# A two-layer encoder step on one core: another order of DMA requests, modulation chunks in pairs, a fifth place for weight tiles and a regrouped opening

## The chip, the cores and the metric

The kernel runs on one core of a Trainium2 chip. The metric is device time in microseconds, the median over several executions; a profiled execution gives the trace.

## The reference, cut to what matters

A trunk of two layers over 2048 prompt tokens and 32 sample tokens, 1024 channels, all fp32. Layer 0 is a pooling mixer, layer 1 a sliding-window attention with 4 key/value groups.

```python
for i in range(DEPTH):                                   # DEPTH = 2
    shift, scale, gate = modulation(c, ada_w[i], ada_b[i])   # silu(c) @ w + b, split in 3
    h = rms_norm(x, norm_g[i]) * (1 + scale[:, None]) + shift[:, None]
    if i % 2 == 0:
        u, gate_path = jnp.split(h @ w_in, 2, axis=-1)
        pooled, st = multiscale_pool(u, hist, hist_pos)      # window means, 4 channel groups
        z = einsum('btgc,gcd->btgd', pooled, w_grp) * pool_scale
        y = (z * silu(gate_path)) @ w_out
    else:
        q, k, v, gate_path = split(h @ w_in)
        o = softmax with sinks and distance penalty over the window
        y = (o * silu(gate_path)) @ w_out
    x = x + gate[:, None] * y
return rms_norm(x, final_g), ...                          # and the new caches
```

The shift is constant over tokens, so `h @ w` is computed from the scaled rows, and the contribution of the shift comes from two extra columns beside them (below: shift columns).

## The kernel before, in words

**Tiling.** The tokens are worked in four parts of 512; part 0 also has the 32 sample tokens and so 544 columns, which it takes in two blocks of 272. First the pooling layer runs for the four parts (`Schedule.pool`), then the attention layer (`Schedule.attention`). Every product is made from fp32 values split into a high and a low half, with three matmuls (high by high, low by high, high by low) per 128 rows of depth. A *unit* is 128 output channels by one block: eight depths, 24 matmuls (line 921). A *weight tile* serves a unit: `pin` 0 to 7 (the u path) and 8 to 15 (the gate path), `grp` 0 to 3 (z), `pout` 0 to 7, and in attention the kv, q, gate tiles and `aout` 0 to 7. A pool part has four groups; group g takes u0, u1 (`pin` 2g, 2g+1), gate0, gate1 and the two z units of `grp` g.

**The ring.** Tiles lie in RING = 4 places, tile j in place j % 4. On its first use a tile is loaded raw, split by ScalarE (high half, line 1525) and GpSimd (low half, line 1785) and stored to DRAM in halves (`keep_tile`, lines 765 and 766). Later uses fetch the two halves, 512 KB each (`fetch_tile`, lines 779 and 780), after the last unit of the tile that held the place. 24 attention tiles are prepared ahead in pool parts 1 to 3 with two places of their own (`fore_raw`, `fore_hi`): FL loads one raw (lines 737 to 748), FW splits it, FS stores the halves (lines 840 and 841). The fore tile i+2 takes the place of tile i, so FL of i+2 waits until FS of i has landed (`fore_kept`).

**The modulation.** Six vectors, each from eight *chunks* of `ada_w` (512 KB, `load_ada`, line 792). A step ADA multiplies one chunk on TensorE (line 952, 8 matmuls of 256 columns in the trace); after eight, ScalarE copies the row (MR, line 1538), TensorE turns it (MT, line 964) and VectorE adds the bias (line 1222). Vector 0 (scale) and 1 (shift) are made in the opening with LANDING = 4 landing places, and the shift vector also makes the shift columns (SH, lines 1237 and 1238). Vectors 2 to 5 are made one per pool part, with CHUNKS = 3 places: chunk i+2 is requested at the step ADA i, as soon as chunk i-1, which held its place, is used.

**The order.** `Schedule` writes one list of steps, and every engine walks it and runs its own share. All DMAs are issued by SyncE's sequencer (SP), so a step on which SP waits delays every DMA behind it. In the opening of before, chunks and x tiles alternate; each x tile is transposed on TensorE (XT, line 977), copied and squared on ScalarE (XS, line 1570), and the eight HS steps make the split halves of h (lines 1584 on ScalarE, 1265 on VectorE). Then come MT of vector 1, SH, and the units of `pin` 0, both blocks; the norm factor (NA, NB) is made between.

In the pool parts the ADA steps stand singly, and each FL directly behind an FS:

```python
            i = EARLY // 3 * (p - 1) + n
            self.steps.append(("FS", i))
            if i + FORE < EARLY:
                self.steps.append(("FL", i + FORE))
...
                if g < 2:
                    self.ada(1)
                elif g == 2 and i:
                    self.ada(1)
```

At the end of an attention part the tiles `aout` 0 to 3 fill the ring while the last scores are worked on. Their units for depths 0 to 6 run early; depth 7 waits for the last group's y. `aout` 4 is fetched after the last unit of `aout` 0, whose place it takes.

Of the kernel before, what the change touches and what calls it, by code (L numbers as in the profile page):

```python
# [44 lines left out]
LANDING = 4  # L45
# [34 lines left out]
class Schedule:  # L80
# [10 lines left out]
    def __init__(self):  # L91
        self.tiles, self.units, self.items, self.steps = [], [], [], []
        self.last_unit = {}
# [23 lines left out]
        load_after = {self.last_unit[j - RING]: j for j in range(RING, len(self.tiles))}  # L117
        steps, self.steps = self.steps, []
        for st in steps:
            self.steps.append(st)  # L120
            if st[0] == "U" and st[3] == KT and st[1] in load_after:
                self.steps.append(("WL", load_after[st[1]]))
# [19 lines left out]
    def group(self, p, j, kind, **more):  # L142

        made = []
        for b, (c0, w) in enumerate(self.blocks(p)):
            u = len(self.units)
            if kind == "out" and more["layer"] and len(self.opened) in self.extra_banks(p):
                bank = len(self.opened)
            else:
                bank = self.rotation  # L150
                self.rotation = (self.rotation + 1) % 3
            if kind == "out" and more["layer"]:
                self.opened.append(u)
            self.units.append(dict(u=u, s=self.stage, p=p, j=j, kind=kind, b=b, c0=c0, w=w, bank=bank, prev=self.last_in.get(bank), **more))
            self.last_in[bank] = u
            made.append(u)
        self.last_unit[j] = made[-1]
        return made
# [41 lines left out]
    def pool(self, p):  # L200
        s = self.steps
        n_tok = TILES + (p == 0)
        if p == 0:
            for t in range(2):
                s.append(("XL", p, t))
            for i in range(self.first):
                self.ada()
                if i == 1:
                    s.append(("HC",))
                if i == KT + 1:  # L210
                    s.append(("MT", 0))
                if i % 2 == 0 and i // 2 - 1 in range(n_tok):
                    t = i // 2 - 1
                    s.append(("XT", p, t))
                    s.append(("XS", p, t))
                    if t + 2 < n_tok:
                        s.append(("XL", p, t + 2))
                if i >= self.first - 4:
                    for k in range(2):
                        s.append(("HS", 0, 2 * (i - self.first + 4) + k))  # L220
            self.split_to(AHEAD - 1)
            s.append(("MT", 1))
            s.append(("SH", 0))
        opening = [0]
        pending = []

        def emit(us):

            for u in us:
                self.project(u)  # L230
                e = [("E1", u)]
                opening[0] += 1
                if p == 0 and opening[0] == 1:
                    s.append(("NA", 0, 0))
                    pending.extend(e)
                    continue
                if p == 0 and opening[0] == 2:
                    s.append(("NB", 0))
                    s.extend(pending)
                if p and opening[0] == 1:  # L240
                    s.append(("NA", p - 1, 1))
                s.extend(e)
# [4 lines left out]
        for g in range(GROUPS):  # L247
            for i in range(2):
                emit(self.group(p, self.tile(("pin", 2 * g + i)), "u", n=2 * g + i, g=g, i=i))
# [11 lines left out]
            for i in range(2):  # L261
# [176 lines left out]
def trunk_kernel(nc, I, O):  # L438
# [3 lines left out]
    with ExitStack() as ctx:  # L442
# [12 lines left out]
        h_all_lo = sb("h_all_lo", [P, KT, SHIFT + COLS], F32R)  # L455
        y_hi, y_lo = sb("y_hi", [P, KT, COLS], F32R), sb("y_lo", [P, KT, COLS], F32R)
# [5 lines left out]
        x_in = x_odd[:, 0:4, :].rearrange("p (a b) c -> p a (b c)", a=2)  # L462
        x_spare = x_odd[:, 4:8, :].rearrange("p (a b) c -> p a (b c)", a=2)
# [45 lines left out]
        hist_rows, mod_rows = bias_flat[0:HIST - 1, :], bias_flat[:, 0:512]  # L509

        offsets = kv_t[:, 0:2 * WINDOW]
        landing = [x_spare[:, 0, :], x_spare[:, 1, :], work[:, 0, :], work[:, 1, :]] + [chunks[:, i, :] for i in range(CHUNKS)]
# [8 lines left out]
        mod_bank = [ps_u[0][:, :], ps_u[2][:, :]] + [ps_s[:, m % 2, :] for m in range(2, 6)]  # L521
# [13 lines left out]
        w_fetched = [sem(f"w_fetched{i}") for i in range(RING)]  # L535
# [3 lines left out]
        x_loaded = [sem("x_loaded0"), sem("x_loaded1")]  # L539
# [131 lines left out]
        def x_row(p, t):  # L671

            return x_in if p == 0 else work
# [1220 lines left out]
```

## Time and profile before

| what | value |
|---|---|
| median of 3 runs | 1662.85 us (1662.70 to 1666.46) |
| the profiled execution | 1663.97 us, span of its trace 1662.2 us |
| mean granted TensorE clock in it | 0.983 |
| TensorE matmul busy | 1572.7 us, 95% of the span |
| VectorE, ScalarE, GpSimd busy | 826.7, 729.9, 421.6 us |
| DMA | 342.10 MB, mean 206 GB/s |

The profile's page gives the shares of the engines, a chain of waits that ended last, and groups of instructions. With one engine at 95%, the views to read are those of where that engine was idle or slow: the waits of TensorE, the granted clock by stretch, and the waits of SP, which issues the transfers.

### The profile page before, as it was taken

The page shows a single profiled execution, that of the slowest core. Times are in us where ns is not written, and L with a number is a line of the kernel's source. Part 1 is how long each engine was busy: PE and PEld are TensorE (multiplying, and loading weights), DVE is VectorE, ACT ScalarE, POOL GpSimd, SP SyncE. Part 2 cuts the span into 40 slices and gives each one's busy share as a digit, 9 for nine tenths or more (in the row PEclk, how much of TensorE's full clock was granted, in tenths as well). Part 3 has the DMA queues.
Part 4 walks back from the last instruction along what each step waited for, and adds up shares of the span by engine and source line. Part 5 has one row for each costly group of instructions (what it writes and reads, how often), then busy time and mean ns, then how long its engine had stood idle before and what let it go on. Part 6 is the DMA issues. An engine that isn't in the chain of part 4 may idle for free.

```text
span 1662.2 us, 28381 instructions
## 1 busy us (share of the span) xinstructions
PE 1572.7 (95%) x9355; PEld 1319.7 (79%) x9355; DVE 826.7 (50%) x2154; ACT 729.9 (44%) x1618; POOL 421.6 (25%) x403
## 2 busy tenths in 40 slices
PE   5899999989999999999889899999899998999997
PEld 2899987777777877888888798888788887888876
DVE  2556335323434344336666634666346664366651
ACT  3444433223232333235555454656436664456642
POOL 0342421112111211112222241333213333123332
PEclk9899999999999999999999999999999999999998
DMA  8787788886888778962222275334463334643313
GB/s 286 267 291 262 265 302 289 299 318 229 281 325 286 272 278 289 335 242 103 103 104 102 102 256 188 142 129 153 151 203 128 128 137 167 211 149 129 131 67 135
DMA packets 174519, 342.10 MB, mean 206 GB/s; under 512 B 22127, under 2 KB 89023, under 8 KB 174126
## 3 DMA queue, kind: packets, MB, share of 16 engines
q1 hardware_dynamic: 174382, 340.29, 58.4%
q8 instruction: 84, 1.38, 0.3%
q14 instruction: 53, 0.43, 0.1%
HBM read 266.13 MB, written 74.31 MB: 205 GB/s over the span
## 4 chain that ended last, share of the span: by engine, by line
PE 75%; DMA 7%; DVE 6%; ACT 4%; issue 3%; SPq 2%; POOL 1%; POOLq 0%; DVEq 0%; ACTq 0%
PE ps_u L921 59%; DMA w_lo_kept<-fore_raw 4%; PE ps_o L1153 4%; PE ps_s L1107 3%; PE ps_t L1126 3%; ACT work L1726 1%; DMA work<-in_x_prompt_dram 1%; DVE work L1453 1%; PE ps_s L921 1%; ACT ps_u L1625 1%; PE ps_s L952 1%; DMA chunks<-in_ada_w_dram 1%; DMA w_raw<-in_pool_w_out_dram 1%; PE ps_t L1166 1%; DVE ps_u L1308 1%
## 5 line engine op out<-in xcount | busy, mean ns | idle before, releaser
L921 PE MATMUL ps_u<-h_all_hi,w_hi 128*128 128x512 f32 (+2 forms) x1440 | 520.4, 361 | 11.9 <-DVE h_all_lo L1238 4.4
L921 PE MATMUL ps_u<-h_all_lo,w_hi 128*128 128x512 f32 (+2 forms) x1440 | 511.2, 355 | 0.0
L921 PE MATMUL ps_u<-h_all_hi,w_lo 128*128 128x512 f32 (+2 forms) x1440 | 510.8, 355 | 0.0
L921 PEld LDWEIGHTS ps_u<-h_all_hi,w_hi 128*128 128x128 f32 x1440 | 274.2, 190 | 66.5 <-issue 22.7
L921 PEld LDWEIGHTS ps_u<-h_all_hi,w_lo 128*128 128x128 f32 x1440 | 274.1, 190 | 36.9
L921 PEld LDWEIGHTS ps_u<-h_all_lo,w_hi 128*128 128x128 f32 x1440 | 274.1, 190 | 34.5
L1308 DVE TENSOR_TENSOR ps_u<-ps_u,rstd_b 128x512 f32<-128x512 f32 (+1 forms) x180 | 107.1, 596 | 274.4 <-PE ps_u L921 266.9
L921 PE MATMUL ps_u<-y_hi,w_hi 128*128 128x512 f32 (+1 forms) x600 | 218.4, 364 | 16.0 <-issue 10.6
L1866 POOL TENSOR_TENSOR work<-work,recip 128x512 f32<-128x512 f32 (+2 forms) x136 | 132.9, 997 | 360.3 <-DVE recip L1470 360.3
L921 PE MATMUL ps_u<-y_hi,w_lo 128*128 128x512 f32 (+1 forms) x600 | 213.2, 355 | 0.0
L921 PE MATMUL ps_u<-y_lo,w_hi 128*128 128x512 f32 (+1 forms) x600 | 212.6, 354 | 0.0
L1726 ACT ACTIVATE work<-work,neg_max 128x256 f32<-128x256 f32 (+1 forms) x272 | 132.1, 487 | 109.1 <-DVE sink_arg L1461 109.1
L1625 ACT ACTIVATE ps_u<-ps_u,wb 128x272 f32<-128x272 f32 (+1 forms) x144 | 73.2, 521 | 160.1 <-DVE ps_u L1308 159.5
L921 PEld LDWEIGHTS ps_u<-y_hi,w_hi 128*128 128x128 f32 x600 | 114.2, 190 | 36.8 <-issue 20.3
L921 PEld LDWEIGHTS ps_u<-y_lo,w_hi 128*128 128x128 f32 x600 | 114.3, 190 | 16.4 <-issue 1.4
L921 PEld LDWEIGHTS ps_u<-y_hi,w_lo 128*128 128x128 f32 x600 | 113.7, 189 | 16.1
L1792 POOL TENSOR_TENSOR fore_raw<-fore_raw,fore_hi 128x1024 fp32r<-128x1024 f32 x24 | 57.5, 2397 | 252.0 <-ACT fore_hi L1529 252.0
L1785 POOL TENSOR_TENSOR w_lo<-w_raw,w_hi 128x1024 fp32r<-128x1024 f32 (+1 forms) x32 | 72.3, 2262 | 145.6 <-ACT w_hi L1525 145.6
L1453 DVE CUSTOM_DVE_ANT_0 work<-ps_s,bias 128x256 f32<-128x256 f32 (+1 forms) x272 | 95.7, 407 | 1.4
L1817 POOL TENSOR_TENSOR acc<-acc,sq 128x512 f32<-128x512 f32 (+1 forms) x48 | 62.7, 1307 | 130.3 <-ACT sq L1667 130.3
L1845 POOL TENSOR_TENSOR y_lo<-acc,y_hi 128x256 fp32r<-128x256 f32 (+1 forms) x72 | 49.2, 684 | 182.2 <-ACT y_hi L1752 182.2
L1625 ACT ACTIVATE work<-ps_u,wb 128x512 f32<-128x512 f32 (+3 forms) x48 | 25.4, 549 | 136.4 <-DVE ps_u L1308 136.4
(210 smaller groups left out, 2237.1 us busy)
## 6 DMA issues: line engine op xcount, KB each, us to landing
w_hi<-w_hi_kept SPq DMA_DIRECT2D x180, 512.0 KB, 4.1
w_lo<-w_lo_kept SPq DMA_DIRECT2D x180, 512.0 KB, 5.2
chunks<-in_ada_w_dram SPq DMA_DIRECT2D x32, 512.0 KB, 6.1
w_hi_kept<-w_hi SPq DMA_DIRECT2D x28, 512.0 KB, 3.3
w_lo_kept<-w_lo SPq DMA_DIRECT2D x28, 512.0 KB, 4.4
w_hi_kept<-fore_hi SPq DMA_DIRECT2D x24, 512.0 KB, 9.1
w_lo_kept<-fore_raw SPq DMA_DIRECT2D x24, 512.0 KB, 10.0
w_raw<-in_pool_w_in_dram SPq DMA_DIRECT2D x16, 512.0 KB, 5.9
```

Source lines behind the costliest of these rows:

```text
L921: last = nc.tensor.matmul(out, w, x, start=(i == 0), stop=(i == n - 1))
L1107: last = nc.tensor.matmul(score_block(it, at + e, k0), q_st[half, q, c0:c0 + P], k[half, d, kc], start=(i == 0), stop=(i == 2))
L1126: last = nc.tensor.transpose(t_flat[:, o:o + P], work[:, a % 2, at * 256 + kt * P:at * 256 + (kt + 1) * P], ident[:, :])
L1153: last = nc.tensor.matmul(ps_o[:, n * 256:n * 256 + 256], v_st[:, d, t + kt, :], pt[:, o:o + 256], start=(i == 0), stop=(i == 2 * len(kts) ...
L1308: V.tensor_tensor(bank[:, 0:w], bank[:, 0:w], rstd_b[:, c0:c0 + w], ALU.mult).then_inc(scaled, 1)
L1453: last = V.tensor_tensor_reduce(out=out, in0=src, in1=b, scale=HEAD_DIM ** -0.5, scalar=LOWEST, op0=ALU.add, op1=ALU.max, accum_out=row_ma ...
L1625: last = A(dst, src, ACT.Identity, bias=wb[:, u["n"], v:v + 1])
L1726: A(x, x, ACT.Exp, bias=neg_max[r, d, at:at + 1], accum_out=row_sum[r, d, at:at + 1])
L1785: G.tensor_tensor(w_lo[:, j % RING, 0:width[j]], w_raw[:, j % RING, 0:width[j]], w_hi[:, j % RING, 0:width[j]].bitcast(F32), ALU.subtract) ...
L1792: G.tensor_tensor(raw.bitcast(F32R), raw, fore_hi[:, i % FORE, :].bitcast(F32), ALU.subtract).then_inc(fore_lo_ready, 1)
L1817: G.tensor_tensor(acc[:, 0:w], acc[:, 0:w], sq[:, 0:w], ALU.add).then_inc(acc_ready, 1)
L1866: last = G.tensor_tensor(x, x, recip[r, d, 2 * n:2 * n + 2].unsqueeze(2).to_broadcast([r.stop - r.start, 2, w]), ALU.mult)
```

## The change

It has five parts.

1. **Opening.** Eight landing places instead of four (a region `opening` that lies over memory of later stages), and five places for the x rows. SP requests the eight chunks of vector 0, then all four x tiles and the sample rows, then weight tiles 0 and 1, the eight chunks of vector 1 (each when its place is free), tiles 2 and 3, the constants, and chunks 16 and 17. On TensorE the eight ADA steps come first, then the transposes with MT of vector 0 among them, then block 1 of `pin` 0 and of `pin` 1, which need no shift columns, with four ADA steps behind each; then MT of vector 1 and block 0 of both. The eviction of the two early units waits for their block 0.
2. **Chunks in pairs.** In groups 0 and 1 of every pool part two ADA steps stand after u1 and two after gate0, in place of eight single ones in groups 0 to 2.
3. **FL later.** FL of a fore tile stands after gate0's step, or after the z units, instead of directly behind the FS before it.
4. **Fifth place.** `aout` 3 goes to a place of its own, `q_st`, fetched after the last scores of the part; the ring skips it.
5. **Fewer waits on TensorE.** Waits on h, y and on a tile's halves stand only at the first unit of a stage or tile.

```diff
-LANDING = 4
+LANDING = 8
...
+        for j, t in enumerate(self.tiles):
+            n = RING
+            if t != ("aout", 3):
+                n, at = at, (at + 1) % RING
+            self.slot.append(n)
+            self.before.append(held.get(n))
+            held[n] = j
...
+        for j, t in enumerate(self.tiles):
+            if t == ("aout", 3):
+                p = self.units[self.last_unit[j]]["p"]
+                load_after[("S", max(x["a"] for x in self.items if x["p"] == p))] = j
...
     def early_out(self, p, n):
 
         if p:
-            i = EARLY // 3 * (p - 1) + n
-            self.steps.append(("FS", i))
-            if i + FORE < EARLY:
-                self.steps.append(("FL", i + FORE))
+            self.steps.append(("FS", EARLY // 3 * (p - 1) + n))
+
+    def early_next(self, p, n):
+
+        i = EARLY // 3 * (p - 1) + n + FORE
+        if p and i < EARLY:
+            self.steps.append(("FL", i))
...
+            self.ada(KT)
+            for t in range(n_tok):
+                s.extend([("XT", 0, t), ("XS", 0, t)])
+                if t == 1:
+                    s.append(("MT", 0))
...
+            late = [self.unit(0, tiles[i], "u", 1, n=i, g=0, i=i) for i in range(2)]
+            for i in range(2):
+                s.append(("U", late[i], 0, KT))
+                if i == 0:
+                    s.append(("NB", 0))
+                self.ada(KT // 2)
+            s.extend([("MT", 1), ("SH", 0), ("HC",)])
+            opened = [[self.unit(0, tiles[i], "u", 0, n=i, g=0, i=i)] for i in range(2)]
...
-                if g < 2:
-                    self.ada(1)
-                elif g == 2 and i:
-                    self.ada(1)
+                if g < 2 and i:
+                    self.ada(2)
...
                 if i == 0:
+                    self.early_next(p, 2 * g)
                     self.early(p, 2 * g + 1)
                     s.extend(late + [("PQ", p, g, 1)])
                     late = []
-                    if g < 3:
-                        self.ada(1)
-                    else:
+                    if g < 2:
+                        self.ada(2)
+                    elif g == 3:
...
+            self.early_next(p, 2 * g + 1)
...
-            for i in range(LANDING):
+            for i in range(KT):
                 load_ada(i)
+            for t in range(TILES):
+                sp.dma_start(x_row(0, t), I["x_prompt"][0, t * P:(t + 1) * P, :]).then_inc(x_first[t], 16)
...
+                if slot == RING:
+                    p = units[sched.last_unit[j]]["p"]
+                    sp.wait_ge(s_ready, sum(1 for x in items if x["p"] <= p))
...
-                    else:
-                        pe.wait_ge(w_fetched[j % RING], 32 * fetches(j))
+                    elif sched.first_unit[j] == u["u"] and k_from == 0:
+                        pe.wait_ge(w_fetched[slot_of[j]], 32 * fetches(j))
```

How the order moves is shown at three places.

**First place: SP in group 0 of pool part 1**, from the fetch after u1 on (`w_hi` and `w_lo` from `_kept` are fetches, `w_hi_kept<-fore_hi` the stores of FS, `fore_raw` the load FL, `chunks` a request for an ADA chunk; `unit_done` is TensorE's count of finished units). Before:

```order
L779 DMA w_hi<-w_hi_kept 128x1024 [waits w_kept1,unit_done]
L780 DMA w_lo<-w_lo_kept 128x1024
L840 DMA w_hi_kept<-fore_hi 128x1024 [waits fore_lo_ready,fore_hi_ready]
L841 DMA w_lo_kept<-fore_raw 128x1024
L744 DMA fore_raw<-in_attn_w_in_dram 128x8x128 [waits fore_kept0]
L792 DMA chunks<-in_ada_w_dram 128x2x512 [waits ada_done]
L779 DMA w_hi<-w_hi_kept 128x1024 [waits w_kept2,unit_done]
```

And now:

```order
L812 DMA w_hi<-w_hi_kept 128x1024 [waits w_kept1,unit_done]
L813 DMA w_lo<-w_lo_kept 128x1024
L879 DMA w_hi_kept<-fore_hi 128x1024 [waits fore_lo_ready,fore_hi_ready]
L880 DMA w_lo_kept<-fore_raw 128x1024
L825 DMA chunks<-in_ada_w_dram 128x2x512 [waits ada_done] x2
L812 DMA w_hi<-w_hi_kept 128x1024 [waits w_kept2,unit_done]
L813 DMA w_lo<-w_lo_kept 128x1024
L773 DMA fore_raw<-in_attn_w_in_dram 128x8x128 [waits fore_kept0]
```

The load that waits for the store has moved behind the next fetch, and two chunks are now requested directly behind the store.

**Second place: SP at the end of an attention part**, where `x_even<-x_mid` is the load of the residual. Before:

```order
L779 DMA w_hi<-w_hi_kept 128x1024 [waits fore_kept1,unit_done]
L780 DMA w_lo<-w_lo_kept 128x1024
L855 DMA x_even<-x_mid 128x4x512 [waits y_stored2,y_stored1,y_stored3,y_stored0,mid_stored0]
L855 DMA x_even<-x_mid 128x4x512
L779 DMA w_hi<-w_hi_kept 128x1024 [waits w_kept0,unit_done]
```

And now:

```order
L812 DMA w_hi<-w_hi_kept 128x1024 [waits w_kept3,unit_done]
L813 DMA w_lo<-w_lo_kept 128x1024
L894 DMA x_even<-x_mid 128x4x512 [waits y_stored2,y_stored1,y_stored3,y_stored0,mid_stored0]
L894 DMA x_even<-x_mid 128x4x512
L812 DMA q_st<-w_hi_kept 128x1024 [waits fore_kept1,s_ready]
L813 DMA q_st<-w_lo_kept 128x1024
L812 DMA w_hi<-w_hi_kept 128x1024 [waits w_kept0,unit_done]
```

The fetch into `q_st` waits for the part's scores (`s_ready`) and not for a unit; the fetch of `aout` 4 has moved ahead of the residual's load and takes the place that `aout` 3 had (the row that waits for `w_kept3`).

**Third place: TensorE in the opening**, from the last transposes on. Before, the modulation row of vector 1 is complete before any unit:

```order
L977 MATMUL ps_s<-ident,x_odd 128x32 [waits x_put_act,x_loaded0]
L977 MATMUL ps_s<-ident,x_odd 128x32 x7
L952 MATMUL ps_u<-work,c_wide 32x256 [waits ada_loaded3]
L952 MATMUL ps_u<-work,c_wide 32x256 x3
L952 MATMUL ps_u<-x_odd,c_wide 32x256 [waits ada_loaded0]
...
L964 MATMUL ps_o<-pick,bias 128x2 [waits mod_rows_ready]
```

And now the first of the two early units follows the transposes, and chunks of vector 1 follow it:

```order
L1013 MATMUL ps_s<-ident,silu_g 128x32 [waits x_put_act,x_first4]
L1013 MATMUL ps_s<-ident,silu_g 128x32 x7
L957 MATMUL ps_u<-h_all_hi,w_hi 128x272 [waits h_hi_ready,w_lo_ready,h_lo_ready,w_hi_ready,mod_ready]
L957 MATMUL ps_u<-h_all_lo,w_hi 128x272
...
L988 MATMUL ps_o<-opening,c_wide 32x256 [waits ada_loaded4]
L988 MATMUL ps_o<-opening,c_wide 32x256 x3
...
L1000 MATMUL ps_o<-pick,bias 128x2 [waits mod_rows_ready]
```

The unit waits for h, its tile's halves and vector 0, and no longer for vector 1.

## Rows read from the trace of the kernel before

**Rows 1.** The page, busy time of TensorE: matmul, then weight loads.

```profile
PE 1572.7 (95%) x9355; PEld 1319.7 (79%) x9355; DVE 826.7 (50%) x2154; ACT 729.9 (44%) x1618; POOL 421.6 (25%) x403
```

**Rows 2.** Waits of TensorE: line, what it waited for, us in total, times, longest.

```profile
PE ps_u L921 <- issue: 15.0, 8, 3.8
PE ps_u L921 <- POOL y_lo L1845: 5.3, 4, 1.6
PE ps_s L977 <- DMA work<-in_x_prompt_dram: 4.5, 3, 2.1
PE ps_u L921 <- DVE h_all_lo L1238: 4.4, 1, 4.4
PE ps_s L952 <- DMA chunks<-in_ada_w_dram: 4.4, 3, 1.9
PE ps_u L921 <- ACT ps_u L1625: 2.5, 2, 1.5
```

**Rows 3.** Waits of SP, which issues every DMA; columns as in rows 2.

```profile
SPq L744 <- DMA w_lo_kept<-fore_raw: 144.2, 15, 10.7
```

**Rows 4.** Timeline, first matmuls after idle time, attention: start, us, what [idle].

```profile
1187.02 0.77 PE L921 MATMUL ps_u<-y_hi,w_hi 128*128 128x512 f32 x1 [3.81 <-issue]
...
1405.97 0.47 PE L921 MATMUL ps_u<-y_hi,w_hi 128*128 128x512 f32 x1 [2.87 <-issue]
...
1622.32 0.47 PE L921 MATMUL ps_u<-y_hi,w_hi 128*128 128x512 f32 x1 [2.89 <-issue]
```

**Rows 5.** Stretches: us, busy by engine (instructions), then granted clock, DMA share, GB/s.

```profile
1186.00:1192.80 6.80, 5.78 (x14) 4.56 (x15) 1.42 (x2) 3.38 (x6) 2.55 (x2) 0.50 1.02 416
1401.00:1407.00 6.00, 3.13 (x15) 2.25 (x14) 2.84 (x4) 4.06 (x6) 2.82 (x3) 1.00 0.80 295
```

**Rows 6.** Chain of waits, pieces with line 921: start us, us, what.

```profile
508.35 8.16 PE ps_u L921 x24
...
1187.02 19.57 PE ps_u L921 x72
...
1405.97 16.95 PE ps_u L921 x72
```

**Rows 7.** Timeline of TensorE, pool part 2 and the opening, units and ADA.

```profile
414.86 0.50 PE L921 MATMUL ps_u<-h_all_hi,w_hi 128*128 128x512 f32 x1
...
421.18 0.50 PE L921 MATMUL ps_u<-h_all_hi,w_hi 128*128 128x512 f32 x1
```

**Rows 8.** Chain of waits, the opening up to gate0 of group 0.

```profile
37.17 4.43 ACT h_all_hi L1584 x11
...
47.24 2.27 DVE h_all_lo L1238
...
49.86 7.61 PE ps_u L921 x48
...
58.48 0.57 PE ps_s L952 x8
59.04 6.33 PE ps_u L921 x48
...
65.94 6.28 PE ps_u L921 x48
```

**Rows 9.** Timeline of SP, part 1, group 0: start us, us, what it issues.

```profile
268.71 0.38 SPq L744 DMA_DIRECT2D fore_raw<-in_attn_w_in_dram  x1
...
271.40 0.74 SPq L792 DMA_DIRECT2D chunks<-in_ada_w_dram  x1
...
273.64 0.43 SPq L841 DMA_DIRECT2D w_lo_kept<-fore_raw  x1
```

**Rows 10.** Instructions on the tile of chunks, 260 to 300 us: issue to landing.

```profile
DMA to landing us min/median/max: 6.6/6.9/8.3
```

**Rows 11.** Chain of waits, 260 to 345 us: a store of FS, to its landing.

```profile
273.64 10.16 DMA w_lo_kept<-fore_raw
```

**Rows 12.** DMA of the first 50 us: GB/s in 40 equal slices of 1.25 us.

```profile
GB/s 0 26 13 104 351 410 400 412 152 243 398 415 401 408 398 108 111 369 369 418 419 393 408 257 379 354 324 98 167 277 143 359 343 351 340 340 372 413 408 419
```

More of the change, by code:

```diff
@@ L142, in group, with unit @@
     def group(self, p, j, kind, **more):
[L144 to L148, printed above, removed]
-            else:
[L150 to L158, printed above, removed]
+        return [self.unit(p, j, kind, b, **more) for b in range(len(self.blocks(p)))]
+    def unit(self, p, j, kind, b, **more):
+        c0, w = self.blocks(p)[b]
+        u = len(self.units)
+        if kind == "out" and more["layer"] and len(self.opened) in self.extra_banks(p):
+            bank = len(self.opened)
+        else:
+            bank = self.rotation
+            self.rotation = (self.rotation + 1) % 3
+        if kind == "out" and more["layer"]:
+            self.opened.append(u)
+        self.units.append(dict(u=u, s=self.stage, p=p, j=j, kind=kind, b=b, c0=c0, w=w, bank=bank, prev=self.last_in.get(bank), **more))
+        self.last_in[bank] = u
+        self.first_unit.setdefault(j, u)
+        self.last_unit[j] = u
+        return u
     def project(self, u, k_from=0, k_to=KT, split=None):
@@ L230, in emit @@
                 self.project(u)
[L231 to L240, printed above, removed]
+                if opened and u == opened[0][0]:
+                    s.extend([("E1", x) for x in late])
+                if p and self.units[u]["n"] == 0:
                     s.append(("NA", p - 1, 1))
-                s.extend(e)
+                s.append(("E1", u))
         if p == 1:
@@ L248, in pool @@
             for i in range(2):
-                emit(self.group(p, self.tile(("pin", 2 * g + i)), "u", n=2 * g + i, g=g, i=i))
+                emit(opened[i] if g == 0 and opened else self.group(p, self.tile(("pin", 2 * g + i)), "u", n=2 * g + i, g=g, i=i))
                 if i == 0:
@@ L580, in keeps @@
         def keeps(j):
-            return sum(1 for i in kept if i <= j and i % RING == j % RING and own(i))
+            return sum(1 for i in kept if i <= j and slot_of[i] == slot_of[j] and own(i))
         def fore_done(eng):
@@ L590, in fetches @@
         def fetches(j):
-            return sum(1 for i in range(j + 1) if i % RING == j % RING and not own(i))
+            return sum(1 for i in range(j + 1) if slot_of[i] == slot_of[j] and not own(i))
         def tile_used(eng, j):
@@ L603, in ada_slot @@
             return (i % LANDING, i // LANDING + 1) if i < first else (LANDING + (i - first) % CHUNKS, (i - first) // CHUNKS + 1)
+        stage_first = set()
+        for stage in range(2 * PARTS):
+            stage_first.add(next(u["u"] for u in units if u["s"] == stage))
+            stage_first.add(next(u["u"] for u in units if u["s"] == stage and u["kind"] == "out"))
         def bank_of(u):
@@ L808, in _ @@
             sp.dma_start(O[7][0, 0, 0:WINDOW - SAMPLE], I["cache_v"][0, 0, SAMPLE:WINDOW]).then_inc(cache_copied, 16)
+            for n in range(CHUNKS - 1):
+                load_ada(first + n)
             for st in steps:
@@ L811, in _ @@
                     i = st[1]
-                    if i < first - LANDING:
-                        load_ada(i + LANDING)
-                    elif i < first:
-                        load_tile(i - first + LANDING)
-                        if i == first - 1:
-                            for n in range(CHUNKS - 1):
-                                load_ada(first + n)
+                    if i < first:
+                        pass
                     elif i + CHUNKS - 1 < KT * len(sched.mods):
@@ L1046, in _ @@
                         for k in range(k_from, k_to):
-                            if u["kind"] != "out":
+                            if u["u"] not in stage_first:
+                                pass
+                            elif u["kind"] != "out":
                                 n = KT * u["s"] + k + 1
@@ L1558, in _ @@
                     _, r0 = tok_span(t)
[L1559 removed]
+                    x_landed(act, p, t)
                     if n == 0:
```

154 lines of the change are left out of this document (78 added, 76 removed).

## Prediction

> **What bounds the kernel now.** The page comes first: TensorE is busy 95% of the span [rows 1], so only its idle and slow stretches can be won, some 80 us, and they lie scattered. The second view is therefore its waits [rows 2]. The largest, 15.0 us in 8 times, is put down to "issue": nothing that the profile shows released it. Three of the eight are 3.81, 2.87 and 2.89 us at the ends of attention parts [rows 4], 9.6 together. The rest, 5.4, and the 2.5 us put down to ScalarE's eviction stand in pool parts 1 to 3 in front of units whose weight tile had just been fetched; I read them as late fetches, 7.9 us. Late x rows (4.5) and late chunks (4.4) come on top. Why are fetches late? The third view, SP's waits, says it: SP stood 144.2 us in 15 times at the load FL, waiting for a store [rows 3]; a store of FS takes 10.16 us to land [rows 11], and whatever is behind FL on SP goes out in one burst afterwards [rows 9]. The fourth view is the granted clock by stretch [rows 5]: after the idle 3.81 us TensorE ran 6.8 us at 0.50 of full speed (1.2 GHz), after 2.87 us at 1.00. The chain gives the price: 72 matmuls took 19.57 us behind the first and 16.95 behind the second [rows 6], so 2.6 us; and 24 took 8.16 in part 3 where a third of 16.95, 5.65, is a unit at full clock, 2.5 more.
>
> All sums below are against the profiled execution, 1663.97 us, which is 1.1 above the median of 1662.85; what 0.3% is, 5 us, is about what a measurement can tell from no change.
>
> **FL later (pool parts 1 to 3).** Each FL now stands one or two fetches behind its store, so SP no longer holds fetches, x loads and chunk requests for 10 us. What goes: the late fetches, 7.9; the late chunks of now, 4.4; and of the x loads 2.8, since two of the three were late by about 2 and one is little touched. The half-clock stretches behind these stalls go with them: three, the dearest 2.5 us [rows 6]; I take 5.5 of between 2.5 and 7.5. FL itself is late next: it still waits for the store, some 4 us rather than 10, beside a unit of 5.65 us; its tile is split only a group later, so I cost that at nothing. Without that cover it would cost up to one wait, 4 us, per FL. Gain: 7.9 + 4.4 + 2.8 + 5.5 = 20.6.
>
> **Chunks in pairs.** A single ADA between units stretches their pitch to 421.18 - 414.86 = 6.32 us [rows 7] against 5.65 bare, 0.67, and its matmuls take 0.57 [rows 8]. The difference, 0.1, is what each change from units to ADA and back costs at least; with the bare unit taken 0.1 lower it is 0.2. Two in a row pay it once. Per pair I take 0.3 of between 0.1 and 0.4: 16 pairs, 4.8 us, 3.6 of it in parts 1 to 3.
>
> The price is the second pair of a group. At the first pair, behind u1, SP issues a fetch of 1 MB, then FS with 1 MB, and only then the two chunks that the second pair needs, as the first order excerpt shows. Call the end of u1 T. The first pair ends at T + 1.3, gate0 at T + 7.0, and there the second pair wants its chunks. The same amount can be read in two views [rows 9, 10]: FL, two fetches (0.5 and 1 MB) and the chunk are 2.6 MB, issued from 268.71 on; the chunk, issued at 271.40, landed 6.9 us later, at 278.3, so 9.6 after the first issue. By that the first new chunk lands at about T + 9.6 and the second 0.5 MB, at some 400 GB/s [rows 12] 1.3 us, later. The stall is 2.6 us, and about 0.7 more since the second chunk then lands 0.7 behind the first one's ADA: 3.3. It comes in groups 0 and 1 of parts 1 to 3, six times: 20 us. Bounds: 0, if the stores don't hold the reads back, and 6, if the chunks land only behind the stores (10.16 from T + 1.9, and 1.3 for the second). I take 3.3 by those nearest rows, which have reads ahead of the chunk and no stores. Behind a stall of about 3 us the clock fell in one of the two cases under 3 us [rows 4] and in the one above: I take four of six at 1.8 us, 7 us.
>
> The Trainium skill, page "DMA: Bandwidth & Descriptors", section "Anatomy of one DMA", gives a transfer a fixed part of about 2.0 us and then its bytes at 436 GB/s, from a fit on another queue kind. By it 2.6 MB would be there 8.0 us after T and 3.1 MB after 9.2, an estimate; the stall would be about 1.9 and the sum some 10 us lower. The measured 9.6 decides here, and what a store ahead of a read does no run here shows yet.
>
> Parts 1 to 3 in all: -20.6 - 3.6 + 20 + 7 = +3, between -24 without a stall and +24 with six of 6 us and 2 of clock.
>
> **Part 0.** Four pairs, -1.2. No stall of FS there, but in group 0 the chunks stand behind the store of tile 3, whose split waits on ScalarE for the late evictions; I put one stall of 4 us. Together +3, from -1 to +6.
>
> **Opening.** Before, gate0 of group 0 began at 65.94, behind SH (ended at 49.5), then two units at half clock in 7.61, and two in 6.33 [rows 8]. Now the DMA does in a fixed order, at about 400 GB/s from 5 us on [rows 12], 4.2 MB of chunks (done at 16), 2.2 MB of x (22), 1 MB of tiles (25), and 4.2 MB of chunks (36). h can begin when the x rows are turned, about 28.6, and its 16 halves at 0.40 us [rows 8], with two splits between, end at 37.4 instead of 43.7. The first early unit runs at about 36 to 40, the second, behind four ADA, at 45 to 48. But vector 1 is then made later: its last ADA at 51, MT and the vector operations to 53.7, SH beside a split at most 2.3 us longer, 55. From there two units instead of four: 6.3, the wait for a bank (the early units are evicted only after their block 0) some 1.3, and the pair 1.4, so gate0 at about 64. Gain 1 to 2; I take 1, with -5 to +5 as bounds, by the 5 us that SH may come earlier or later.
>
> **Fifth place.** `aout` 4 no longer waits for `aout` 0's last unit, and is fetched with the other tiles during the scores; `aout` 5 takes over that wait, but its unit comes a unit of 5.65 us later, more than the longest stall of 3.81. So 9.6 us go [rows 4]. `aout` 3 is fetched after the last scores, ahead of the last group's softmax and products. The wait for y_lo, 5.3 in four times [rows 2], stays. Of the half clock behind the stalls, one stretch of 2.6 [rows 6] and one behind 1622.32 that I put a little lower, I take 3.4. Together -13, between -9 and -15.
>
> **Dropped waits** on TensorE: nothing. They were met, and the matmuls are paced by their columns; at most 1 us either way.
>
> **Sum:** -1 + 3 + 3 - 13 = -8; 1656 for the profiled execution, about **1654.5** against the median.
>
> **The rivals.**
>
> *The chunks come in time.* If reads pass the stores, the chunks are there about 1.3 + 1.6 us after T plus 6.6, the least that was measured [rows 10], which is near 2 us of stall, or none at all when the queue is idle. With 0 to 1.5 us per second pair and no fallen clock, 27 become some 7, and the sum is -28: 1635, range 1627 to 1645. For it: the burst behind a released FL, which stood in front of the chunk [rows 9], is gone. Against it: measured beside reads alone, no case lies under 6.6 [rows 10]. Chance 0.27.
>
> *The second pair costs more than all gains: slower.* One mechanism: the place is SP behind FS, the price that of chunks landing after the store. Without stalls the gains are 1 + 1.2 + 24.2 + 13 = 39; seven stalls (six and that of part 0) decide at 39 / 7 = 5.6 us each, clock loss included. The upper bound of 6 and 2 us of clock would be 8: 56 - 39 = +17, 1680. For it: a store's 10.16 us [rows 11]. Against it: half of that store's time was the burst in front of it. Chance 0.13, at 1668 to 1682.
>
> *The change does less than it says.* The late fetches or the `aout` stall remain, because what made them late was the full queue and not SP's place in it: then the 7.9 or the 9.6 stay, and the second pair's stall cancels the rest; 1660 to 1666. For it: 416 GB/s in the window behind 1187.02 [rows 5]. Against it: the 3.81 us ended with a fetch asked for only after `aout` 0. Chance 0.10.
>
> **How the numbers follow.** My forecast has 0.50 and runs from 1645 to 1661. A little under nine tenths of it lies below 1657.9, where faster by over 0.3% begins, so faster is 0.42 + 0.27 = 0.69, same 0.08 + 0.10 = 0.18, slower 0.13. The range leaves out half of the slower case and the lower half of the first rival: 1634 to 1667. Its centre is lower than the point because two of the other cases lie on either side.
>
> **What would show it.** Right: SP's wait at FL shrinks from 10 to 4 or so each; the "issue" waits in front of units fall from 15.0 to under 3; the waits of ADA on chunks rise from 4.4 to 20 or more, six of about 3.3 us, in front of the second pair; no idle time over 2 us before `aout` 4; gate0 of group 0 starts at 62 to 67. Wrong: chunk waits below 6 (the first rival), or above 35 with stretches at 1.2 GHz behind each (the second), or a wait of unit `aout` 3 or 5.

## The result, and the profile after

The changed kernel takes 1675.15 us (median of 5, 1671.50 to 1676.16) against 1662.85 us before (median of 5 on the same chip, 1662.54 to 1667.01): a ratio of 1.0051, 95% interval 1.0031 to 1.0072. It is slower, and the time lies outside the range of 1634 to 1667. The profiled execution took 1675.15 us, its span is 1673.4.

The waits of TensorE in the changed kernel, the lines that answer to [rows 2]:

```profile
PE ps_s L988 <- DMA chunks<-in_ada_w_dram: 32.4, 15, 5.0
PE ps_u L957 <- POOL w_lo L1823: 9.9, 1, 9.9
PE ps_u L957 <- POOL y_lo L1883: 5.3, 4, 1.6
PE ps_s L1013 <- DMA work<-in_x_prompt_dram: 2.6, 1, 2.6
PE ps_u L957 <- ACT work L1661: 1.7, 2, 1.3
```

The line of 15.0 us put down to "issue" in front of line 921 is gone, and so are the 4.4 us before the shift columns' units (1.0 us is left). In their place TensorE waits 32.4 us for chunks, where it waited 4.4. The 9.9 us are a new wait of the opening, for the first weight tile's split, in front of the first unit at 34.07; the kernel before had its first unit at 49.86 [rows 8]. SP's waits at FL did what the prediction said they would; these lines answer to [rows 3]:

```profile
SPq L773 <- DMA w_lo_kept<-fore_raw: 53.3, 15, 5.4
...
SPq L771 <- DMA w_lo_kept<-fore_raw: 14.0, 4, 5.3
```

In the first line, 15 waits fell from 9.6 us each to 3.6. So the repair worked, and a new stall ate its gain. Where that stall lies can be read by laying the start times of the same unit in both traces side by side (first unit of each stretch, in us; the last line is the last unit's last matmul):

| first unit of | before | after | after minus before | gained or lost in the stretch before it |
|---|---|---|---|---|
| the fifth of the program | 65.88 | 67.88 | +2.0 | opening +2.0 |
| pool part 1 | 227.86 | 240.95 | +13.1 | part 0 +11.1 |
| pool part 2 | 400.62 | 415.59 | +15.0 | part 1 +1.9 |
| pool part 3 | 569.28 | 586.34 | +17.1 | part 2 +2.1 |
| attention part 0 | 728.86 | 754.82 | +26.0 | part 3 +8.9 |
| the end | 1646.01 | 1657.34 | +11.3 | attention -14.6 |

Inside parts 1 to 3 the difference jumps by 5.8 and 1.8, 6.3, 6.5, 3.8, 5.8 and 0.9, and 5.4 us, each time at the second pair of a group 0 or 1: 36 us in six places. Between the jumps it falls back by the gains. In part 0 two jumps of 6.8 and 1.7 at the second pair of group 0 make 8.5 of the 11.1. One of the six on TensorE's timeline (part 1, group 0; u1 has just ended at 255.96):

```profile
255.96 1.07 PE L988 MATMUL ps_s<-chunks,c_wide 128*32 128x256 f32 x16
...
266.16 1.07 PE L988 MATMUL ps_s<-chunks,c_wide 128*32 128x256 f32 x8 [3.38 <-DMA chunks<-in_ada_w_dram]
268.09 1.08 PE L988 MATMUL ps_s<-chunks,c_wide 128*32 128x256 f32 x8 [0.86 <-DMA chunks<-in_ada_w_dram]
269.10 0.79 PE L957 MATMUL ps_u<-h_all_hi,w_hi 128*128 128x512 f32 x1
```

The first pair (x16) is done in 1.07 us. The second was wanted at 266.16 - 3.38 = 262.78, 6.8 us after u1, and had its chunks 10.2 and 12.1 us after u1. On SP's timeline, the answer to [rows 9]:

```profile
256.06 0.32 SPq L812 DMA_DIRECT2D w_hi<-w_hi_kept  x1
256.42 0.43 SPq L813 DMA_DIRECT2D w_lo<-w_lo_kept  x1
256.95 0.38 SPq L879 DMA_DIRECT2D w_hi_kept<-fore_hi  x1
257.37 0.43 SPq L880 DMA_DIRECT2D w_lo_kept<-fore_raw  x1
257.85 2.00 SPq L825 DMA_DIRECT2D chunks<-in_ada_w_dram  x2
```

This is the order that the first excerpt of the change showed: fetch, store, then both chunks, within 2.7 us of u1's end. How long a chunk took from request to landing between 250 and 300 us, the answer to [rows 10]:

```profile
DMA to landing us min/median/max: 8.2/8.8/9.4
```

And the clock behind such a stall, with the windows that answer to [rows 5]; the second is attention at the place where the kernel before stood idle for 3.81 us:

```profile
266.00:276.50 10.50, 9.48 (x40) 6.33 (x41) 1.59 (x3) 1.58 (x2) 2.36 (x1) 0.67 0.73 268
...
1207.50:1214.00 6.50, 6.50 (x29) 5.26 (x29) 1.48 (x3) 4.89 (x9) 3.92 (x4) 1.00 0.97 378
```

Part 0 has a stall of its own, which the chain of waits tells as a story, from a split on GpSimd over the stores that waited for it to the chunk:

```profile
69.23 3.05 POOL w_lo L1823
...
72.35 0.32 SPq L794
...
73.19 0.72 SPq L825
...
73.96 6.54 DMA chunks<-in_ada_w_dram
...
81.62 7.96 PE ps_u L957 x48
```

Two units then took 7.96 us instead of 6.28 [rows 8]. The wait itself, on TensorE's timeline, where gate0's last matmul had started at 73.96:

```profile
79.22 1.08 PE L988 MATMUL ps_s<-chunks,c_wide 128*32 128x256 f32 x8 [4.98 <-DMA chunks<-in_ada_w_dram]
80.54 1.08 PE L988 MATMUL ps_s<-chunks,c_wide 128*32 128x256 f32 x8 [0.23 <-DMA chunks<-in_ada_w_dram]
```

### The profile page after: what moved, and what is told of

Its sections match the earlier page's. It is cut to its first block, busy times and chain, and to the rows that moved or that the text cites. A ratio compares the mean times of both kernels' runs of the same rounds, so it can differ in the third digit from the quotient of the medians.

```text
span 1673.4 us, 26317 instructions
## 1 busy us (share of the span) xinstructions
PE 1574.2 (94%) x9355; PEld 1322.5 (79%) x9355; DVE 829.6 (50%) x2154; ACT 729.2 (44%) x1618; POOL 422.9 (25%) x403
## 3 DMA queue, kind: packets, MB, share of 16 engines
q8 instruction: 76, 1.25, 0.3%
## 4 chain that ended last, share of the span: by engine, by line
PE 72%; DVE 6%; ACT 6%; DMA 5%; issue 5%; POOL 2%; SPq 1%; POOLq 0%; DVEq 0%; ACTq 0%
PE ps_u L957 57%; DMA chunks<-in_ada_w_dram 4%; PE ps_o L1189 4%; PE ps_s L1143 3%; PE ps_t L1162 3%; ACT work L1764 1%; PE ps_s L957 1%; DVE work L1489 1%; ACT ps_u L1661 1%; DVE ps_u L1344 1%; POOL w_lo L1823 1%; DMA w_raw<-in_pool_w_out_dram 1%; ACT silu_g L1679 1%; ACT h_all_hi L1618 1%; DVE ps_o L1519 1%
## 5 line engine op out<-in xcount | busy, mean ns | idle before, releaser
L957 PE MATMUL ps_u<-y_hi,w_hi 128*128 128x512 f32 (+1 forms) x584 | 211.4, 362 | 5.6 <-POOL y_lo L1883 5.3
L957 PE MATMUL ps_u<-y_hi,w_lo 128*128 128x512 f32 (+1 forms) x584 | 207.0, 354 | 0.0
L957 PE MATMUL ps_u<-y_lo,w_hi 128*128 128x512 f32 (+1 forms) x584 | 206.6, 354 | 0.0
L957 PEld LDWEIGHTS ps_u<-y_hi,w_hi 128*128 128x128 f32 x584 | 110.2, 189 | 24.6 <-issue 8.1
L957 PEld LDWEIGHTS ps_u<-y_lo,w_hi 128*128 128x128 f32 x584 | 110.1, 189 | 16.1 <-issue 1.4
L957 PEld LDWEIGHTS ps_u<-y_hi,w_lo 128*128 128x128 f32 x584 | 109.9, 188 | 15.6
```

What stands on the lines that cost most here:

```text
L957: last = nc.tensor.matmul(out, w, x, start=(i == 0), stop=(i == n - 1))
```

## The experiments

The theory after this reading: the second pair of a group is the whole loss, since its chunks are asked for only when u1 ends, behind a fetch and a store; the rest of the change gains what was forecast. Rivals: the opening loses; or the queue is full, and FL's move only changed who waits. All ratios are to the kernel before, run on the same chip; its own median there lay between 1664 and 1670 us, so runs on different chips are compared by their ratios and not by their times.

### Single ADA steps again

```diff
-                if g < 2 and i:
-                    self.ada(2)
+                if g < 2 or g == 2 and i:
+                    self.ada(1)
...
-                    if g < 2:
-                        self.ada(2)
-                    elif g == 3:
+                    if g < 3:
+                        self.ada(1)
+                    else:
```

> The change with its ADA steps single again, as before (after u0, u1 and gate0 of groups 0 and 1, after u1 and gate0 of group 2); all else of the change stays. Theory: the second pair of groups 0 and 1 is what loses. In the changed kernel's trace each of the six in parts 1 to 3 costs about 6.0 us against the kernel before, 36 in all, and the one of part 0 about 8. Without pairs these go, and some 5 us of pairing are lost: 1675 - 36 - 8 + 5 = about 1636, waits of ADA on chunks under 8 us instead of 32. Rival 1, the DMA queue is simply too full and the load FL moved later only changes who waits: other stalls of the same sum come up, 1660 to 1672. Rival 2, the opening is what loses: part 0 stays some 10 us behind the kernel before and the total stays above 1665.

Measured: 1632.42 us (4 runs, 1632.32 to 1633.21), ratio 0.9802 (0.9777 to 0.9827). TensorE's list of waits has none for chunks any more. Taking the pairs alone out of the change wins 0.0249 of the time, some 41 us, so the theory stands, and both rivals fall. SP's wait at FL stays short, so FL's move is not what the singles undo:

```profile
SPq L773 <- DMA w_lo_kept<-fore_raw: 64.4, 15, 7.9
```

### Chunk requests ahead of the store

```diff
+                if g < 2 and i:
+                    self.ada(2)
                 if i == 0:
                     self.early(p, 2 * g)
                 else:
                     self.early_out(p, 2 * g)
-                if g < 2 and i:
-                    self.ada(2)
```

> The change with the two ADA steps after u1 set ahead of FS on SP, so that the two chunk requests stand ahead of the two stores of 0.5 MB (still behind the fetch of 1 MB). TensorE's order is the same. Theory: the chunks are late by their place behind fetch and stores; asked for 0.9 us after u1 and with 1 MB less in front, the first lands about 7 us and the second about 8.5 us after u1, so each second pair waits for about 1 to 1.5 us instead of 4.2 to 5.7 and the clock stays up: about 1647 (range 1640 to 1655). Rival: a transfer takes 8 us or more from its request whatever stands in front, because the fetch and the chunks share the queues: landing at 9 to 10 us after u1, a wait of 3 us stays, 1660 to 1666.

Measured: 1660.51 us (10 runs, 1657.48 to 1667.70), ratio 0.9976 (0.9960 to 0.9993): the rival's number. The same second pair as above, with u1 ended at 257.36:

```profile
266.30 0.64 PE L988 MATMUL ps_s<-chunks,c_wide 128*32 128x256 f32 x8 [2.12 <-DMA chunks<-in_ada_w_dram]
267.59 0.97 PE L988 MATMUL ps_s<-chunks,c_wide 128*32 128x256 f32 x8 [0.64 <-DMA chunks<-in_ada_w_dram]
```

8.9 and 10.2 us after u1 instead of 10.2 and 12.1. The megabyte of stores had moved behind the chunks and they came 1.3 and 1.9 us sooner, less than the 2.6 us that 1 MB takes at 400 GB/s. The DMA view of 256 to 272 us (slices of 0.4 us) shows how the queue ran:

```profile
GB/s 0 0 0 0 0 0 164 317 348 338 379 430 410 236 179 164 225 184 220 195 179 225 261 323 430 425 425 415 420 420 410 430 410 440 420 399 297 255 261 216
```

About 400 GB/s for the fetch, then some 200 from the 14th to the 22nd slice, while the chunks were due, then 420. The Trainium skill, page "DMA: Bandwidth & Descriptors", section "Queues, rings and completion order", says that each DMA engine takes descriptors in the order of its ring, but that data descriptors carry no barrier. The trace fits the first half: what stands in front counts. That what stands behind may count too was left for the next experiment.

### No store near the chunks

```diff
                 if i == 0:
                     self.early(p, 2 * g)
-                else:
-                    self.early_out(p, 2 * g)
...
                 if i == 1:
                     self.early_out(p, 2 * g + 1)
+                    self.early_next(p, 2 * g)
                 if i == 0:
-                    self.early_next(p, 2 * g)
...
                         if p == 2:
                             s.append(("SH", 1))
+                    self.early_out(p, 2 * g)
```

> The change with pairs, but the store FS of 1 MB that stood between u1 and the chunk requests stands behind the chunk requests of gate0 instead, and the load FL that needs it behind the next FS. Between u1 and gate0 SP then asks only for the fetch of 1 MB and two chunks. In e2_chunks_first the stores only moved behind the chunks, the chunks still took 8.0 and 8.8 us from request to landing, and the DMA moved only 164 to 260 GB/s for some 3.5 us of that. Theory: the stores running beside the chunks hold them; without stores 2 MB at about 400 GB/s land 6 to 7.5 us after u1, the second pair waits for 0 to 1 us and the clock stays up: about 1640 to 1648. Rival: the time from request to landing is long for the reads alone (an idle queue that starts slowly): waits of 2 to 3 us stay, 1655 to 1662.

Measured: 1649.77 us (4 runs, 1644.00 to 1657.32), ratio 0.9893 (0.9853 to 0.9933). It lies between the two numbers. Some 5 us of the waits that are left are part 0's, which this edit doesn't touch:

```profile
PE ps_s L987 <- DMA chunks<-in_ada_w_dram: 14.0, 14, 4.8
```

The same second pair, u1 ended at 255.95:

```profile
264.20 0.64 PE L987 MATMUL ps_s<-chunks,c_wide 128*32 128x256 f32 x8 [1.43 <-DMA chunks<-in_ada_w_dram]
265.48 0.64 PE L987 MATMUL ps_s<-chunks,c_wide 128*32 128x256 f32 x8 [0.64 <-DMA chunks<-in_ada_w_dram]
```

8.3 and 9.5 us: another 0.7 for stores that only stood behind. But with no store near them the first chunk is still 1.4 us late and the two waits of the place are 2.1 us, as the rival had it. Of the 10.2 us the stores make 2; the other 8 are a fetch of 1 MB and the chunk, asked for on a queue that had run empty. Whether a store in front holds a chunk longer than a read of the same size was not tried.

### Asking one step earlier, with pairs and with singles

The first kernel is the last one with each request a step ahead, and in part 0 the first pair set ahead of tile 3's store; the second has single ADA steps instead.

```diff
-            for n in range(CHUNKS - 1):
+            for n in range(CHUNKS):
                 load_ada(first + n)
...
-                    elif i + CHUNKS - 1 < KT * len(sched.mods):
-                        load_ada(i + CHUNKS - 1)
+                    elif i + CHUNKS < KT * len(sched.mods):
+                        load_ada(i + CHUNKS)
```

> e7_store_later (pairs, no store between u1 and the chunk requests) with each chunk asked for one step earlier: chunk i+3 at the step ADA i, as soon as ADA i has freed its place, three instead of two asked for ahead, and in part 0 the first pair's requests ahead of the store of tile 3. The second pair's first chunk is then there long before, and its second is asked for 0.8 us after u1 with only 1 MB in front. Theory: lateness of the request is all that pairs lose by; with the second chunk there at 6.5 to 7.5 us after u1, when it is needed, the waits on chunks fall from 14.0 us to under 4, and the saving by pairing (0.1 to 0.4 us for each of 16 pairs) shows against e10_singles_early: 1 to 6 us below it, about 1628. Rival: the pairs lose by something else as well (two ADA in a row hold the units' banks or their evictions): 3 us or more above e10_singles_early with chunk waits gone.

> The same as e9_pairs_early with single ADA steps (and the store of tile 3 in its place). No chunk is late in it. Theory: equal to e1_singles within 2 us, since there no chunk was waited for either and the requests' order has slack: ratio to the kernel before 0.979 to 0.981. Rival: the store set later makes fetches late, 3 us or more above.

Measured: with pairs 1630.92 us (1627.68 to 1634.71), ratio 0.9789 (0.9758 to 0.9820); with singles 1633.20 us (1632.77 to 1633.92), ratio 0.9802 (0.9778 to 0.9827), the same as singles without the earlier requests. TensorE's wait in the kernel with pairs:

```profile
PE ps_s L992 <- DMA chunks<-in_ada_w_dram: 4.2, 4, 1.6
```

So no loss by pairs is left once the request comes earlier. The time of the pairs is 2.3 us below that of the singles by the medians, 4.2 by the spans of the profiled executions (1626.8 and 1631.0); the intervals overlap, so a gain from pairing of the forecast size is likely and not shown. The waits that are left, all of a pair's second chunk, are just above the 4 us expected.

### Without the fifth place

```diff
-            if t != ("aout", 3):
+            if t != ("aout", KT):
...
-            if t == ("aout", 3):
+            if t == ("aout", KT):
```

> The change without its fifth place: aout 3 in the ring again, all else stays. Theory: the attention parts of the changed kernel are 14.1 us shorter by the units' start times, and the fifth place alone does it: the idle times of 3.8, 2.9 and 2.9 us before aout 4 return, with 4 to 5 us of lower clock behind them; 1675 + 14 = about 1689. Rival: the gain of attention comes from the dropped waits of TensorE or another part; the time stays within 4 us of 1675.

Measured: 1689.38 us (4 runs, 1684.42 to 1691.87), ratio 1.0141 (1.0113 to 1.0168), 0.0090 or 15 us above the change. In TensorE's waits the idle times return, this time with the fetch named as what ended them:

```profile
PE ps_u L957 <- DMA w_lo<-w_lo_kept: 8.7, 3, 3.1
```

### FL behind its store again, with single ADA steps

```diff
-            self.steps.append(("FS", EARLY // 3 * (p - 1) + n))
+            i = EARLY // 3 * (p - 1) + n
+            self.steps.append(("FS", i))
+            if i + FORE < EARLY:
+                self.steps.append(("FL", i + FORE))
...
-                    self.early_next(p, 2 * g)
...
-            self.early_next(p, 2 * g + 1)
```

> The change with single ADA steps (e1_singles, 1632.4) and with FL back directly behind the FS whose store it waits for; the rest of the change stays. Theory: FL moved later is worth the 20.6 us that the prediction gives it, so SP waits some 200 us at FL again, the late fetches, chunks and x loads return: 1632 + 20 = about 1653 (1648 to 1658). Rival: with single steps and the fifth place the fetches have slack enough, and FL's place is worth little: 1632 to 1640.

Measured: 1650.34 us (4 runs, 1648.93 to 1656.89), ratio 0.9907 (0.9870 to 0.9943) against 0.9802: FL's place is worth 0.0105, some 17 us. The waits of SP and of TensorE that return:

```profile
SPq L774 <- DMA w_lo_kept<-fore_raw: 137.1, 15, 10.9
```

```profile
PE ps_u L958 <- DMA w_lo<-w_lo_kept: 7.0, 6, 2.7
...
PE ps_s L989 <- DMA chunks<-in_ada_w_dram: 4.3, 2, 4.1
```

The 7.0 us in six waits are what the prediction read as 7.9 us of late fetches under the names "issue" and "ScalarE". The third kernel of the next experiment, where `aout` 3 is in the ring too, shows 15.1 us in seven waits for a fetch, against the 15.0 us in eight of "issue" [rows 2]:

```profile
PE ps_u L958 <- DMA w_lo<-w_lo_kept: 15.1, 7, 3.0
```

### The opening, three ways

The old opening with the rest of the change; the old opening with the rest and single ADA steps; and the new opening, with the dropped waits, alone. In the first, among others:

```diff
-LANDING = 8
+LANDING = 4
...
-            self.ada(KT)
...
+            for t in range(2):
+                s.append(("XL", p, t))
+            for i in range(self.first):
+                self.ada()
```

> The change with the opening of before (four landing places, chunks and x rows alternating, four units of the first two tiles after the shift columns); pairs, FL later, fifth place and dropped waits stay. Theory: the opening itself loses 2 us up to gate0 of group 0, and it makes the stall of 5 us (8 with the clock) at group 0's second pair of part 0, since the store that stands before the chunk requests waits for the split of tile 3, which waits on ScalarE behind the late evictions. With the old opening the splits are done early and both go: 1675 - 2 - 8 = about 1665. Rival: the stall of part 0 belongs to the pairs whatever the opening; only the 2 us go, 1672 to 1674. A time above 1677 would mean that the opening gains something that the start times do not show.

> The kernel before with FL later, the fifth place and the dropped waits, and nothing else: opening and single ADA steps of before. Theory: the opening is worth nearly nothing either way; e1_singles reaches the units of group 0 some 0.7 us later than the kernel before, so 1632.4 - 0.7 = about 1631.5 (1629 to 1634). Rival: the new opening gains or loses more behind that point, through the chunks and tiles of part 0: off by over 4 us, below 1628 or above 1636.

> The kernel before with the new opening and the dropped waits alone (single ADA steps, FL behind its FS, no fifth place). Theory: the opening is worth 0 to 2 us of loss: e4_fl_behind had a ratio of 0.9907 to the kernel before, and the fifth place is worth 14 us or 0.0085, so the ratio is 0.998 to 1.002. Rival: the parts do not add, because the stalls that FL's waits make hide or double others: ratio below 0.995 or above 1.004.

Measured: 1673.61 us (6 runs), ratio 1.0057 (1.0037 to 1.0077) against 1.0051; 1631.97 us (4 runs), ratio 0.9781 (0.9753 to 0.9809) against 0.9802; and 1663.65 us (10 runs), ratio 0.9989 (0.9972 to 1.0005). In all three pairings the opening is worth nothing that can be measured. In the first, part 0's stall shrank as the theory had it, since the chunks were asked for at 68.19 and not at 73.19:

```profile
75.00 0.64 PE L982 MATMUL ps_s<-chunks,c_wide 128*32 128x256 f32 x8 [0.65 <-DMA chunks<-in_ada_w_dram]
76.27 0.64 PE L982 MATMUL ps_s<-chunks,c_wide 128*32 128x256 f32 x8 [0.64 <-DMA chunks<-in_ada_w_dram]
```

1.3 us of waiting in place of 4.98 and 0.23; in the profiled executions part 1 starts 5 us sooner (235.95 against 240.95). Parts 1 to 3 then took 2 us more than in the change (752.06 less 235.95, against 754.82 less 240.95), so the two profiled executions end 3.0 us apart (spans 1670.4 and 1673.4). The ratios show no difference, but an interval of 0.002 to either side is some 3 us and could hide it. The theory's 1665 missed; why parts 1 to 3 give back 2 us was not tried.

### TensorE's waits of before

```diff
-                    if sched.first_unit[j] == u["u"] and k_from == 0 and own(j):
+                    if own(j):
...
-                            if u["u"] not in stage_first:
-                                pass
-                            elif u["kind"] != "out":
+                            if u["kind"] != "out":
```

> The change with single ADA steps (e1_singles) and all of TensorE's waits of before at every unit and depth. Theory: the waits are met and cost nothing: 1632.4 within 1.5 us. Rival: each wait costs some nanoseconds on TensorE; with some ten thousand of them dropped, 5 us or more slower: 1637 and above.

Measured: 1632.65 us (4 runs, 1632.30 to 1634.48), ratio 0.9790 (0.9764 to 0.9815). The dropped waits were free, as forecast.

## Why the prediction was wrong

**The step that failed** is the price of the second pair: the sum had 20 + 7 + 4 = 31 us for seven of them, and they took 44.5. The place and the order were right; the size was not, and it was multiplied by seven. That is 13.5 of the some 20 us by which the sum was off; most of the rest is gains that came out smaller.

| term | forecast | measured |
|---|---|---|
| FL later, with late fetches, chunks, x rows and clock | -20.6 | about -17 (ratio 0.9907 against 0.9802) |
| pairing itself, parts 0 to 3 | -4.8 | -2.3 by the medians, not clear of noise |
| second pairs of parts 1 to 3 | +20 and +7 of clock | +36 with the clock |
| second pair of part 0, group 0 | +4 | +8.5 with the clock (jumps of 6.8 and 1.7) |
| opening to the fifth unit | -1 | +2.0 in the trace, nothing in the time |
| fifth place | -13 | about -15 (ratio 1.0141 against 1.0051) |
| dropped waits | 0 | 0 |
| sum | -8 | about +10 (the medians: +12.3) |

**How the size came out too small.** The prediction put the chunks at 9.6 and 10.9 us after u1 and took 7.0 as the time of need. They came at 10.2 and 12.1, and were needed at 6.8. The two waits of a place, 3.4 and 0.9 us in this one, were 4.4 us together in the mean of the six, against 3.3. The nearest rows had reads in front of the chunk; here a store of 1 MB stood there, and moving it behind the chunks brought them 1.3 and 1.9 us, moving it away 0.7 more. In the 7 us from the first matmul of each of the six late pairs on, the granted clock was 0.51, 0.60, and four times 0.76, so it fell at each of them and not at four; in five of the six an ADA of the pair took 1.0 to 1.1 us for its eight matmuls, against 0.64 in the same view where the clock was up. A price of 3.3 us of waiting and 1.2 of clock became 36 / 6 = 6.0 in all.

The estimate from the Trainium skill, 8.0 and 9.2 us from page "DMA: Bandwidth & Descriptors", section "Anatomy of one DMA", was further off than the row: the two chunks took 10.2 and 12.1 us in the changed kernel, and 8.3 and 9.5 with 1 MB less asked for. The stall that the prediction drew from that estimate, 1.9 us, should be 1.6 by its own numbers: 1.0 for the first chunk, and 0.6 since the second lands 1.2 later and an ADA takes 0.57.

**The rival that came true** is the second: slower, by the second pair, at the place behind FS, deciding from 5.6 us per stall. The measured mean over the seven is (36 + 8.5) / 7 = 6.4. Against gains of 39 that alone makes some 5 us slower; the kernel came out 12.3 slower, mostly since gains were smaller too. The rival's account of the cause, chunks landing only behind the stores, was half right: the stores make about 2 of the 10.2 us, and a request at the end of u1 is too late even without any store near it. Of its sign, chunk waits above 35 us with stretches at 1.2 GHz behind each, the waits fell short (32.4 us) and the clock fell behind each stall. It was given 0.13, with the price as one best value. With seven equal stalls, an uncertainty of 1.5 us in one is 10 us in the sum, as much as the whole forecast gain. The range was also set too low for that chance: its upper end, 1667, leaves out the whole of this case (1668 to 1682) and not half of it.

**The first rival** (chunks in time) fell: no chunk between 250 and 300 us landed in under 8.2 us.

**Right**: FL's waits shrank as forecast; the unnamed waits were late fetches, as the experiments with FL behind its store name them; the fifth place took all the idle time before `aout` 4 and its clock; no wait of line 957 for a fetch came in its place. **Wrong, at no cost**: the opening. It was forecast to gain 1 us and lost 2 up to the fifth unit in the trace (67.88, outside the 62 to 67 that was named as a sign), with the shift columns at 57.0 and not at 55; the time shows neither. A slip of reading: the dearest half-clock stretch, at 508.35, stands in part 2 and not in part 3.

**What beats both kernels.** The change with single ADA steps, with either opening, is about 2% faster than the kernel before (0.9802 and 0.9781), and pairs with requests one step earlier and the store moved are level with it (0.9789).

## What to carry to other kernels

When work that consumes transfers is bunched, the time between request and use shrinks for the second of a bunch even if the mean stays: write down for each request the moment it is issued, what stands in front of it in the same queue, and the moment of need, and move the request before moving the work. A load that waits for a store's landing holds everything behind it on the issuing engine; setting it one or two requests later was worth 17 us here. And where one uncertain price occurs seven times, its bounds times seven belong in the range.

## What the runs showed of the hardware that was not expected

A request for 0.5 MB, issued 0.8 us after a fetch of 1 MB on an otherwise empty queue, took 7.3 us to land, though the 1.6 MB are 3.9 us at 400 GB/s. This is the kernel with no store near the chunks; SP's timeline, then its DMA view of 253 to 269 us (slices of 0.4 us):

```profile
256.05 0.32 SPq L811 DMA_DIRECT2D w_hi<-w_hi_kept  x1
...
256.89 0.94 SPq L824 DMA_DIRECT2D chunks<-in_ada_w_dram  x2
```

```profile
GB/s 231 87 26 10 0 0 0 0 0 0 195 256 399 328 389 420 394 261 230 195 292 297 312 353 312 251 143 256 348 323 374 307 461 379 369 282 169 230 230 220
```

The first bytes move in the slice from 257.0 on, about 1 us after the request. The fetch then reaches some 400 GB/s, but from 259.8 to 263.8, while the two chunks were due, the mean is 265 GB/s. So the reads are slow there with no store behind them; with stores behind, in the kernel with chunks ahead of the stores, it was about 200 GB/s for 3.5 us. In the opening of the kernel before, chunks were read at about 400 GB/s [rows 12]. Why the same reads run at half to two thirds of that rate here is open; it wasn't tried.
